# First block in three groups of tokens instead of two, and an embedding folded into a product as one more column

**Profiler page.** The page is one execution under the profiler, slowest core; times in us unless marked ns, Lnnn a source line. Parts: engine busy times, 40 slices in busy tenths (PEclk is TensorE's granted clock), DMA queues, the critical chain, the costliest instruction groups (busy, mean ns, idle before and its releaser), DMA issues.

```text
span 2839.7 us, 32710 instructions
## 1 busy us (share of the span) xinstructions
PE 2468.4 (87%) x11674; PEld 1671.4 (59%) x11674; DVE 1652.4 (58%) x4163; ACT 1060.0 (37%) x2827; POOL 658.6 (23%) x569
## 2 busy tenths in 40 slices
PE   8999999989999775967996967848689999998999
PEld 7886666766655333654654633425368776665884
DVE  2101311488784667877699887787989617412430
ACT  1101302243333684154434366753633315412210
POOL 0000000122332444333322344454422002100110
PEclk9999999989999997987998868769889999999999
DMA  6545243699999999999989999999999543433443
GB/s 202 193 151 170 95 138 128 226 377 391 402 414 418 408 418 394 418 418 402 363 346 365 417 368 409 398 422 418 417 418 417 203 159 118 145 130 111 150 154 126
DMA packets 161266, 838.85 MB, mean 295 GB/s; under 512 B 17432, under 2 KB 21928, under 8 KB 95312
## 3 DMA queue, kind: packets, MB, share of 16 engines
q0 software_dynamic: 73728, 536.90, 46.2%
q1 hardware_dynamic: 82752, 287.75, 28.5%
q10 hardware_dynamic: 4624, 12.11, 1.2%
HBM read 828.27 MB, written 8.41 MB: 295 GB/s over the span
## 4 chain that ended last, share of the span: by engine, by line
PE 49%; DMA 11%; DVE 10%; ACT 7%; issue 2%; POOL 1%; ACTq 0%; DVEq 0%; SPq 0%
PE ps L973 22%; DMA BIG<-in_uv,BIG 9%; PE ps L1243 5%; PE ps L1216 5%; PE ps L993 4%; PE ps L994 4%; PE ps L974 3%; DVE BIG L2152 2%; DVE X L2129 2%; PE ps L1187 1%; DMA RING<-in_w_cq 1%; PE ps L1166 1%; ACT L1586 1%; POOL BIG L2372 1%; ACT BIG L1394 1%
## 5 line engine op out<-in xcount | busy, mean ns | idle before, releaser
L2372 POOL DMA_INDIRECT BIG<-in_uv,BIG x512 | 615.4, 1202 | 1570.0 <-PE ps L1243 588.2
L973 PE MATMUL ps<-BIG,RING 128*128 128x256 f32 x3472 | 815.8, 387 | 14.3 <-DMA RING<-in_w_cq 5.0
L973 PEld LDWEIGHTS ps<-BIG,RING 128*128 128x128 f32 x3472 | 664.4, 194 | 169.3 <-issue 34.9
L2152 DVE CUSTOM_DVE_ANT_0 BIG<-BIG 128x1024 f32<-128x1024 f32 x512 | 620.4, 1219 | 188.7 <-DMA BIG<-in_uv,BIG 187.1
L2129 DVE SCALAR_TENSOR_TENSOR X<-BIG,small,X 128x1024 f32<-128x1024 f32 x228 | 292.1, 1281 | 46.6 <-ACT small L1590 46.6
L1586 ACT ACTIVATE small<-small 128x1 f32<-128x1 f32 x512 | 102.0, 199 | 554.3 <-DVE small L2152 551.3
L973 PE MATMUL ps<-WK,RING 128*128 128x256 f32 x1232 | 282.6, 381 | 1.8 <-DVE WK L1821 0.8
L973 PEld LDWEIGHTS ps<-WK,RING 128*128 128x128 f32 x1232 | 234.8, 191 | 36.1 <-issue 1.5
L993 PE MATMUL ps<-RING,BIG 128*128 128x512 f32 (+1 forms) x448 | 225.0, 584 | 5.5 <-DVE BIG L1881 2.3
L994 PE MATMUL ps<-RING,BIG 128*128 128x512 f32 (+1 forms) x448 | 222.6, 578 | 0.0
L1414 ACT ACTIVATE BIG<-ps 128x256 f32<-128x256 f32 (+2 forms) x143 | 56.7, 399 | 437.6 <-PE ps L974 379.5
(11 more groups left out here) (284 smaller groups left out, 2940.6 us busy)
## 6 DMA issues: line engine op xcount, KB each, us to landing
RING<-in_w_up SPq DMA_DIRECT2D x88, 512.0 KB, 3.8
RING<-in_w_down SPq DMA_DIRECT2D x66, 512.0 KB, 3.3
RING<-in_w_pq SPq DMA_DIRECT2D x32, 512.0 KB, 5.1
RING<-in_w_cc SPq DMA_DIRECT2D x16, 512.0 KB, 8.6
RING<-in_w_cx SPq DMA_DIRECT2D x16, 512.0 KB, 3.5
RING<-in_w_cb SPq DMA_DIRECT2D x16, 512.0 KB, 5.3
RING<-in_w_cv SPq DMA_DIRECT2D x16, 512.0 KB, 5.6
RING<-in_w_gc SPq DMA_DIRECT2D x16, 512.0 KB, 4.9
```

The source lines that it names most:

```text
L973: e.matmul(ps[:, 0:256], W[:, j, :], src[:, j, 0:256], start=j == 0, stop=False)
L2152: e.tensor_tensor_reduce(out=u, in0=HF[:, t % 2, :], in1=u, scale=1.0, scalar=0.0, op0=ALU.mult, op1=ALU.add, accum_out=dots[:, k % 8:k % ...
L2372: e.indirect_dma_start(out=slot[i], out_offset=None, in_=I["uv"], in_offset=bass.IndirectOffsetOnAxis(ap=IDX[:, t, c:c + 1], axis=0)).then ...
```

**Old kernel.**

| | us |
|---|---|
| median of three runs | 2839.64 |
| profiled execution, its own time | 2841.45 |
| span of the profile | 2839.7 |
| TensorE busy (mean granted clock 0.92) | 2468.4 (87%) |
| VectorE busy | 1652.4 (58%) |
| ScalarE busy | 1060.0 (37%) |
| gathers, q0: 536.90 MB | 46.2% of 16 DMA engines' span |
| weights and the rest, q1: 287.75 MB | 28.5% of 16 DMA engines' span |

**Computes.**

```python
# block one, x: (1, 512, 1024)
h = rmsnorm(x); cb, cc, cx, q, k, v, gc, ga = split(h @ w_in)       # eight 1024x1024 products
y_conv = (cb * causal_conv3(cc * cx)) @ w_conv_out
y_attn = diff_attention(q, k, v, rel_bias, lam) @ w_attn_out        # 8 heads, causal
x = x + (sigmoid(gc) * y_conv + sigmoid(ga) * y_attn) @ w_mix_out
x = x + cross_attention(rmsnorm(x), rmsnorm(mem), w_cq, w_ckv, w_co)
hf = rmsnorm(x)
q = (hf @ w_pq)                                                      # 1024 -> 2048
sc = einsum(q, sub_keys); top 16 of each half, top 16 of the 256 sums, for 8 heads
act = gelu(einsum('td,thkd->thk', hf, peer_u[experts]))              # 128 rows of u per token
x = x + einsum('thk,thkd->td', softmax(top) * act, peer_v[experts])  # 128 rows of v per token
x = rmsnorm(x)
# block two
x = x + mixers(x) @ w_out_2      # compressed/selected/window attention (causal), gated MLP, 31-tap conv
                                 # compressed keys: gelu((windows of k + cmp_pe) @ cmp_w1) @ cmp_w2
x = x + cross_attention_2(x); x = x + conv_ffn(x)                    # d_ff 2816
```

**Patch.** Block one is now walked in three groups, tile 0, tile 1, and tiles 2 and 3 (`ONE`); block two keeps its two groups (`TWO`). The part without gathers is block one for tile 0 alone, and `work` then runs it for tile 1 and again for tiles 2 and 3, each time with all of its weights. The keys and values of both earlier groups are stored and fetched for the causal attention. Products over a group of one tile have 128 columns where they had 256. In block two the 32 position embeddings of the compressed keys no longer have products of their own in the first group, but stand as columns behind the keys, so that the same matmuls carry 17 columns instead of 15. `PACE`, `SHARE` and `CHOICE` have new values.

```diff
+ONE, TWO = Groups(0, 1, 2), Groups(0, 2)
+OF = {1: ONE, 2: TWO}
-PACE = {"p0": 3.06, "m1": 2.51, "d1": 2.75, "a1": 3.1, "x1": 3.22, "p1": 2.76, "mem": 2.82, "s0": 2.7, "n0": 2.02, "y0": 2.41, "u0": 3.7}
-SHARE = {"p0": 3, "m1": 5, "d1": 6, "a1": 0, "x1": 0, "p1": 6, "mem": 2, "s0": 3, "n0": 6, "y0": 1, "u0": 0}
-CHOICE = (0.85, 2.0, 2.0, 1.54, 1.87)
+PACE = {"p0": 3.51, "m1": 3.6, "d1": 3.34, "a1": 3.09, "x1": 3.99, "p1": 4.72, "m2": 5.36, "d2": 3.6, "a2": 4.29, "x2": 3.37, "p2": 3.65,
+        "mem": 3.14, "s0": 2.92, "n0": 2.65, "y0": 2.32, "u0": 2.75}
+SHARE = {"p0": 1, "m1": 6, "d1": 1, "a1": 2, "x1": 2, "p1": 4, "m2": 0, "d2": 4, "a2": 0, "x2": 0, "p2": 0, "mem": 6, "s0": 3, "n0": 6,
+        "y0": 0, "u0": 2}
+CHOICE = (1.0, 2.0, 1.32, 1.46, 1.93)
...
     def work(self):
         yield from self.scores(0, True)
-        yield 0, "mark", "b"
-        self.stage = "m1"
-        for step in self.mixer(1):
...
-            while step[1:3] == ("chunk", "k") and (1, 3) not in self.chosen:
+        for h in range(1, ONE.last + 1):
+            yield 0, "mark", ("b", h)
+            for step in self.mixer(h):
...
+                while step[1:3] == ("chunk", "k") and (ONE.first(h) - 1, 3) not in self.chosen:
                     yield "wait"
...
+            yield 0, "kv_in", h
+            yield from self.cross(1, h, True)
+            self.stage = f"p{h}"
+            yield from self.experts(h, True)
+            yield from self.scores(h, True)
...
             def proj_T(site, h, c, m, k):
+                n = width(site, h)
                 for j in range(7):
-                    e.matmul(ps[:, 0:256], W[:, j, :], src[:, j, 0:256], start=j == 0, stop=False)
+                    e.matmul(ps[:, 0:n], W[:, j, :], src[:, j, 0:n], start=j == 0, stop=False)
...
             def cmp1(h, s, k):
-                if h == 0:
-                    pp = [bank("pe0", s, g) for g in range(2)]
-                    for l in range(32):
-                        for g, pr in enumerate(prs):
-                            mm = e.matmul(pp[g][pr, 0:1], W1[g][l // 16][:, l % 16, :], col("pe", 32 * s + l)[pr, :],
-                                          start=l == 0, stop=l == 31)
...
+            def cmp_in(h, s, i, k):
+                if h == 0 and s == 0 and i == 0:
+                    for j in range(2):
+                        e.tensor_copy(KN[:, j, 256:288], col("pe", 32 * j, 32)).then_inc(dve.sem, dve("pe_in"))
```

More of the change, by code:

```diff
@@ L82, with __init__, first, size @@
     bn_stats = bn_aggr = op
-QUICK = {("x", 1, 0): "mx", ("ffn", 0): "co", ("x", 2, 1): "ou", ("ffn2", 1): "xo"}
+class Groups:
+    def __init__(self, *begins):
+        self.begins, self.last = begins, len(begins) - 1
+    def first(self, h):
+        return self.begins[h]
+    def size(self, h):
+        return (self.begins + (4,))[h + 1] - self.begins[h]
+    def tiles(self, h):
+        return range(self.first(h), self.first(h) + self.size(h))
+    def of(self, t):
+        return max(h for h in range(self.last + 1) if self.begins[h] <= t)
+ONE, TWO = Groups(0, 1, 2), Groups(0, 2)
+OF = {1: ONE, 2: TWO}
+MEMORY = ("mk", "mv", "nk", "nv")
+BLOCK_TWO = ("qn", "kn", "vn", "zg", "zc", "ou", "xq", "xo", "up", "dn")
+QUICK = {("x", 1, 0): "mx", ("ffn", 0): "co", ("x", 2, TWO.last): "ou", ("ffn2", TWO.last): "xo"}
+def groups(site):
+    return TWO if site in BLOCK_TWO else ONE
+def n_tiles(site, h):
+    return 2 if site in MEMORY else groups(site).size(h)
 def weave(*gens):
@@ L171, in proj_T, with proj_tok @@
             yield (0, "out_T") + held
-    def proj_tok(self, site, h, n, lean, first=0, quick=None):
+    def proj_tok(self, site, h, n, lean, begin=0, quick=None):
         held = None
-        for c in range(first, n):
+        cost = 1.7 * n_tiles(site, h)
+        for c in range(begin, n):
             for j in range(4):
@@ L206, in da @@
     def da(self, h):
-        for step in self.phase(True, (((5.0 if h == 0 else 9.0), "da", h, i) for i in range(20))):
-            self.norming = h == 1 and step[3] >= 18
+        n = 8 * ONE.size(h)
+        for step in self.phase(True, (((5.0 if h == 0 else 9.0), "da", h, i) for i in range(n + 4))):
+            self.norming = h > 0 and step[3] >= n + 2
             yield step
@@ L260, in mixer @@
         yield from self.da(h)
+        if h < ONE.last:
+            yield 0, "heads_out", h
         yield 0, "mark", ("ms", h)
@@ L276, in cross @@
         yield from self.norm(("x", layer, h), lean)
-        if layer == 2 and h:
-            yield from self.last(0)
+        if layer == 2 and h == TWO.last:
+            yield from self.last(TWO.last - 1)
         yield 0, "mark", ("xq", layer, h)
@@ L286, in cross_rest @@
         yield 0, "mark", ("xs", layer, h)
-        yield from self.phase(True, ((4.0, "cross", layer, h, i, lean) for i in range(12)))
-        quick = None if lean else ("ffn", 0) if layer == 1 else ("ffn2", 1)
+        yield from self.phase(True, ((4.0, "cross", layer, h, i, lean) for i in range(4 * OF[layer].size(h) + 4)))
+        quick = None if lean else ("ffn", 0) if layer == 1 else ("ffn2", TWO.last)
         yield from self.proj_tok("co" if layer == 1 else "xo", h, 2, lean, quick=quick)
@@ L300, in scores @@
     def scores(self, h, lean):
-        if h == 1:
+        if h == ONE.last:
             self.lent_from = self.last_in.get(7)
         def lists(c):
-            if h == 1 and c == 3:
+            if h == ONE.last and c == 3:
                 for i in range(8):
                     yield 0, "trans", ("mem", 2), i, lean
-            for t in range(2):
+            for t in range(ONE.size(h)):
                 yield 0.9, "scores", h, c, t, lean
-            if h == 1 and c == 1:
+            if h == ONE.last and c == 1:
                 yield 0, "mark", ("mem", 2)
@@ L333, in choose @@
     def choose(self, t, p, pace):
-        for rnd, first, n in ((0, 4 * p, 4), (1, 2 * p, 2)):
+        for rnd, begin, n in ((0, 4 * p, 4), (1, 2 * p, 2)):
             for hf in range(2):
-                for i in range(first, first + n, 2):
+                for i in range(begin, begin + n, 2):
                     yield 1.5 * pace, "top", t, rnd, hf, i
@@ L364, in second @@
         gap = 2.6 if lean else 0
-        if h:
+        if h == TWO.last:
             yield from self.enter(1, 0)
@@ L396, in second @@
         gap = 2.6 if lean else 0
[L397 to L400, removed]
+        n = 8 * TWO.size(h)
+        other = {}
+        for c in range(TWO.size(h)):
+            other[1 + c] = ("gmlp_norm", h, c)
+            other[4 + c] = ("gmlp", h, c)
+            other[n + 4 - TWO.size(h) - 2 + c] = ("conv_out", h, c)
+        other[n + 2] = ("y_sq", h, 1)
+        other[n + 3] = ("y_sq", h, 2)
+        self.crowded = True
+        for step in self.phase(True, ((9.5, "nsa", h, i) for i in range(n + 4))):
+            self.norming = lean and step[3] >= n + 2
             yield step
@@ L423, in second @@
         yield from self.proj_T("up", h, 11, lean)
-        if h:
+        everything = tuple(range(2 * TWO.size(h)))
+        if h == TWO.last:
             for f in range(16):
@@ L469, in work @@
+        self.stage = "mem"
+        for step in self.memory():
+            while step[1:3] == ("chunk", "nv") and (2, 3) not in self.chosen:
                 yield "wait"
             yield step
[L471 to L480, removed]
-            yield "wait"
@@ L482, in work @@
[L482 to L488, removed]
+        for h in range(TWO.last):
+            while ("total", TWO.first(h) + TWO.size(h) - 1) not in self.reached:
+                yield "wait"
+            for step in self.second(h, True):
+                if step[1] == "mark" and step[2][0] in ("s2", "nsa", "y", "up"):
+                    self.stage = {"s2": "s", "nsa": "n", "y": "y", "up": "u"}[step[2][0]] + str(h)
+                yield step
@@ L489, in work @@
+        while ("total", 2) not in self.reached:
+            yield "wait"
+        yield 0, "final_in", "fa", TWO.last
         yield from self.enter(0, 4.0)
@@ L514, in peers @@
                 late.append(k)
[L515 to L519, removed]
+                if not self.norming:
+                    n += SHARE[self.stage]
+                    if n >= 6:
+                        n -= 6
+                        self.pe_sums[t].append(k)
+                if c == 1 and t:
                     yield 0, "total", t - 1
-                    self.reached.add(f"total{t - 1}")
+                    self.reached.add(("total", t - 1))
                 yield PACE[self.stage], "pace"
[L523 to L527, removed]
+            self.reached.add(("rows", t))
+        for k in late:
+            yield 0, "add", k
+        yield 0, "total", 3
+        self.reached.add(("total", 3))
     def steps(self):
@@ L533, in steps @@
         yield "banks", 8
-        yield from (s[1:] for s in self.second(1, False))
+        yield from (s[1:] for s in self.second(TWO.last, False))
 def program(nc, I, out):
```

(67 more changed lines are left out.)

720 lines of the change are left out of this document (379 added, 341 removed).

**Estimate beforehand.** The prediction took TensorE to bound the head and the last 644 us, and full DMA engines the 1650 us middle. 2840 - 215 (head) + 163 (middle) = 2788, stated as 2785 us; range 2735 to 2850.

**Outcome.** New time over old: 1.0136, so slower.

The changed kernel takes 2881.01 us (median of four runs, 2877.98 to 2887.13) against 2840.03 us of the kernel before on the same chip. The ratio of runs taken beside each other is 1.0136, with a 95% interval of 1.0119 to 1.0153 (the two medians alone would give 1.0144). It is slower by 1.4%.

The account below looks back on a forecast made before the run.

Parts of the forecast that it names:

- the head saves 215 us: Stretch before the first gather: one tile computed instead of two, so gathers begin about 215 us earlier, near 330 us.
- the middle pays 163 us: Stretch with gathers: one more pass over the first block's weights, about 67 MB at 410 GB/s, costs 163 us.
- The price of a product with 128 columns: In the head: 0.145 us per 128-column instruction, from the scores' short bursts, against 0.23 us for 256 columns.
- The rival's fear: 128-column matmuls are held to the weight loads' rate, so the head saves only 150 us; chance of slower 0.15.
- The channel-side products: In the head: some 10.5 weight matrices save about 12 us each, 125 us.
- The token-side products: In the head: they halve, three matrices saving 16 us each, 49 us.
- everything else: In the head: attention, cross-attention and norms for one tile save 40 us, by estimate.
- the bytes: In the middle: 15 matrices of 4.2 MB and some scratch, about 67 MB more to move.
- a DMA stretch: From first to last gather, 1650 us: DMA engines nearly always full at 377 to 422 GB/s.
- TensorE's extra work there: In the middle: some 300 us more for TensorE, some weighted sums given to VectorE, both expected to fit under DMA.
- The 256 products of the embedding: In the middle: the embedding's products give TensorE some 10 us that the end hardly sees.
- The strongest way to slower: Slow 128-column matmuls: head saves only 150 us, TensorE limits 1060 us of the middle; about 2890 us; slower 0.15.

**Why the prediction was wrong.**

The forecast was 2785 us, 2% faster, from two terms: the head saves 215 us, and the middle pays 163 us for the transfer of one more pass of weights. The first term was right to the microsecond, in part by luck. The second was of the wrong kind and too small: with 216 us saved and a kernel 41 us longer, the middle cost 257 us. The kernel became 1.4% slower.

**Right: what the head saves.** The first gather was to start near 330 us instead of 545 us; it started at 329.7 us. The price of a product with 128 columns came from a short burst of the scores, 0.145 us for an instruction where one with 256 columns takes 0.23 us. In the first 400 us of the changed kernel, most of which run without gathers, 1813 instructions of the width 128 took 203.7 + 44.4 us, 0.137 us each:

```profile
L1093 PE MATMUL ps<-BIG,RING 128*128 128x128 f32 x1587 | 203.7, 282 | 6.5 <-DMA RING<-in_w_cx 2.2 <-DVE BIG L1948 1.7 <-DVE BIG L1951 1.6
L1094 PE MATMUL ps<-BIG,RING 128*128 128x128 f32 x226 | 44.4, 279 | 0.0
```

The rival's fear, that such products are held to the rate of the weight loads (a load stands in the trace with 0.19 to 0.20 us), did not come true.

That the sum came out to the microsecond is luck in part. Up to the second load of `w_cc` the kernel before ran 556 us and the changed one 327 us, 229 us less (the first gather stands just before this load in the one and just behind it in the other, hence 216). The channel-side products took 379 us there before and 228 us after, 152 us less where 125 were put: a pass has twelve matrices' worth of them (ten, and `w_pq`, which counts as two) and not 10.5, while at the two prices quoted one would save 11 us and not 12. The token-side products saved the 49 us forecast, and everything else 28 us instead of 40.

**Right: the bytes.** About 67 MB more were forecast; the page counts 907.65 MB moved instead of 838.85 MB, 69 MB more.

**Wrong: that the bytes set the time of the middle.** The prediction read DMA engines "nearly always full at 377 to 422 GB/s" as "a DMA stretch", charged the new pass at 410 GB/s, and took TensorE's extra work there to fit under it. That is the step that failed. In the kernel before, with 55 MB less of weights in that stretch (345 instead of 403 GB/s), the first block's pass took 822 instead of 840 us and the whole kernel 0.7% less. In the changed kernel the same 55 MB were worth 12 us of the kernel in one pass and 6 us in the other. The DMA engines were full, and yet the bytes of the weights hardly held the kernel. TensorE was busy for 702 of the 840 us at the same time, so that both were near their limit, and a price for bytes alone misses the other one. (Whether the constants which weave the gathers in had brought both to the same height was not tested.)

**Main cause: the first block for tile 1 was moved out of the stretch without gathers into one in which TensorE's work was already the greatest part of what set the time.** Without gathers the first block took 229 us less (556 to 327 us), TensorE 223 us less busy. Beside the gathers it took 280 us more (840 to 1120 us), TensorE 180 us more busy, although VectorE made 177 of the weighted sums there instead of 95 and TensorE's rows for the sums fell from 173 to 96 us; without them its work grew by about 257 us. What shows it: with 64 KB instead of 512 KB in each weight buffer of both passes beside the gathers, so that bytes could not hide it, halving the channel-side products (those with a column for each token) took 149 us more out of the two passes (from 442 and 655 us, each with its own buffers thinned, to 387 and 561 us; the kernel came to 2723.7 us, ratio 0.9575). TensorE was busy 217 us less there, so that a microsecond of its work was worth 0.69 us of time. Cutting VectorE's busy time there from 769 to 345 us, by dots and sums over 64 columns, took only 25 us beyond the smaller buffers (kernel 2832.6 us). In the kernel before, halving the same products on top of the smaller transfers took 71 us out of the pass, 822 to 751 us, for 127 us less of TensorE, 0.56. With the bytes of the weights left in place, the same cut in the pass of tiles 2 and 3 alone gave less, 56 us (663 to 607 us) for 139 us. At 0.56 to 0.69 the 257 us of added work are worth some 145 to 177 us of the 280 us, by estimate. Moving work between the stretches is then a trade, and no fill of idle time.

**Why the trade was a losing one.** Two more costs lie in the middle. First, a tile walked alone is dearer: beside the gathers a 128-column instruction took (178.1 + 38.5) / 1539 = 0.141 us and a 256-column one (299.3 + 54.1) / 1459 = 0.242 us, so two single tiles cost 0.28 us where a pair costs 0.24. Over the kernel these products rose from 963 to 1013 us, by 50 us:

```profile
L1093 PE MATMUL ps<-BIG,RING 128*128 128x128 f32 x1345 | 178.1, 286 | 28.8 <-DMA RING<-in_w_ga 10.7 <-DMA RING<-in_w_cq 5.6 <-DMA RING<-in_w_ya 3.4
L1094 PE MATMUL ps<-BIG,RING 128*128 128x128 f32 x194 | 38.5, 281 | 0.0
...
L1093 PE MATMUL ps<-BIG,RING 128*128 128x256 f32 x1277 | 299.3, 387 | 14.0 <-DVE BIG L2000 6.2 <-DVE BIG L1982 3.8 <-DMA RING<-in_w_cq 2.5
L1094 PE MATMUL ps<-BIG,RING 128*128 128x256 f32 x182 | 54.1, 379 | 0.0
```

The Trainium skill, in "TensorE: Matmul & The Clock Gate", section "Back-to-back issue gap", has the spacing in a stream of pairs of load and product set by both operations. The trace is in line with that: half of the columns took 0.141 us, more than half of 0.242 us.

Second, TensorE was idle for 1120 - 882 = 238 us of the stretch instead of 840 - 702 = 138 us. In the pass for tiles 2 and 3 it was idle for 663 - 550 = 113 us, less than before, so the added idle time is that of tile 1's pass, 457 - 332 = 125 us, and 90 us of it lie between 500 and 700 us, from the attention on. The time from the last load of `w_v` to the first one of `w_ya` holds the attention. The rows are that of tile 0 in the changed kernel, without gathers, then that of tile 1 beside them (which also reads the keys of tile 0): in the changed kernel; with thin weight buffers in its pass; with these in both passes and light work on VectorE; with these in both passes and half of the products; and with the constants that put fewer gathers into it (POOL has the gathers, with their number):

```profile
131.00:199.00 68.00, 65.61 (x293) 45.00 (x292) 14.44 (x66) 18.67 (x63) 0.00 (x0) 1.00 0.55 180
...
500.00:625.60 125.60, 54.98 (x267) 32.00 (x267) 94.64 (x171) 59.43 (x154) 51.27 (x39) 0.62 1.02 410
...
500.00:623.00 123.00, 55.27 (x267) 32.76 (x266) 93.40 (x169) 59.45 (x155) 51.59 (x39) 0.61 0.95 378
...
488.70:609.30 120.60, 53.22 (x267) 31.53 (x266) 31.04 (x169) 58.96 (x154) 36.79 (x39) 0.63 0.97 385
...
469.00:587.40 118.40, 51.05 (x242) 28.45 (x242) 94.61 (x171) 59.42 (x154) 51.39 (x39) 0.61 0.99 392
...
488.90:590.50 101.60, 50.86 (x258) 30.90 (x258) 73.61 (x144) 54.67 (x136) 38.32 (x30) 0.63 1.00 397
```

Fewer bytes of weights, less work on VectorE and half of the products each leave it at 118 to 123 us, but nine gathers less took 24 us away, 2.7 us each, and 1.05 MB at 397 GB/s are 2.6 us. So here the bytes of the gathers most likely set the time; a run with smaller gathers was not made. In the changed kernel the issue of one load of `w_ga` lasted 24.2 us there, where none of them lasted over 2.2 us in the kernel before. Another landed 27.2 us after its issue, and TensorE waited 10.4 us at one stroke for these loads. The two passes of the changed kernel spent 125 + 178 = 304 us between these two loads beside the gathers, where the kernel before spent 227 us, 77 us more; without gathers it was 68 instead of 106 us, 38 us less. Of the 280 - 229 = 51 us that the middle took back beyond what the head saved, that is 39 us.

The stretch of the second block beside the gathers became 19 us shorter; it has 333 matmuls fewer (3456 to 3123). The 256 products of the embedding are among them, 11.8 us of TensorE where some 10 were forecast, and 72 for the weighted sums (162 to 148 us). Neither was changed alone.

```profile
L1108 PE MATMUL ps<-cols,RING 64*64 64x1 f32 x256 | 11.8, 225 | 0.0
```

**The strongest way to slower, named beside the forecast** (TensorE as the limit for 1060 us with two passes ahead of tile 2's lists, 2890 us) came close: the first block beside the gathers took 1120 us, the kernel 2881 us. That the totals are so near is luck in part. It tied the limit to slow 128-column products, which it did not need: with 150 us saved in the head it left 200 us for the middle, where 216 and 257 us were measured.

**The constants.** With 23 gathers moved from tile 1's pass to the pass of tiles 2 and 3, the first lost 43 us and the second gained 35 us (kernel 2874.4 us). A gather costs 1.5 to 1.9 us of a pass as a whole, also where the DMA engines had room. Other values of PACE, SHARE or CHOICE were not tried.

**What to carry to other kernels.**

A stretch into which several streams are woven can have two limits near the same height, and the row that reads 99% is only one of them. Before work is moved into such a stretch, add up the busy time of each engine there, and charge the moved work on every one that is near its limit, here also on TensorE (702 of 840 us) and not at the transfer rate alone. Then look at the parts of the stretch one by one: an attention with little work for TensorE and many gathers was most likely held by their bytes, the products around it were not. Groups half as wide pay twice: for the weights, and for the 0.04 us by which two instructions of 128 columns are dearer than one of 256.

**What was not expected of the hardware.**

A DMA share of 0.99 at 403 GB/s over 840 us did not mean that the kernel waits for all of these bytes: at 0.91 and 345 GB/s the same pass took 822 instead of 840 us, and a window that went from 408 to 219 GB/s held the same 19 gathers and 95 us of TensorE. The Trainium skill, in "Perfetto Trace Analysis", section "Identifying the Most-Contended Engine", has the busy share of the 16 DMA engines as misleading and turns to the rate out of HBM instead; the first half agrees with these runs. The rate misled here as well, as 403 GB/s is close to the 422 GB/s of the highest slice, and the measurement decides. Share and rate looked the same, 1.02 and 410 GB/s, in tile 1's attention, where nine gathers less did shorten it.
